# Stores of the bf16 weight copies moved from SyncE's queue to ScalarE's, the loads of copies two blocks behind, and another order of the last sums

**Profile.** How to read it: one execution, slowest core, us unless ns; L and a number is a source line. 1 busy time by engine, 2 the same in 40 slices (tenths; PEclk the granted TensorE clock), 3 DMA queues, 4 the chain that set the end, 5 groups by cost and what they waited for, 6 DMA issues and landing times.

```text
span 3186.3 us, 55120 instructions; the slowest of 8 cores (3165.2 to 3186.3 us)
## 1 busy us (share of the span) xinstructions
PE 3111.7 (98%) x17025; PEld 1497.0 (47%) x17025; DVE 1825.4 (57%) x2941; ACT 1598.7 (50%) x3445; POOL 715.0 (22%) x821
## 2 busy tenths in 40 slices
PE   6999999899999999999999999999999999999997
PEld 3544544445444454544445444454444445444453
DVE  3554554565655656556665655656556665556654
ACT  5545455265453654536455453654536455453652
POOL 1232112131222212222131222212222131222213
PEclk9999999999999999999999999999999999999999
DMA  9999878866676666768666676667667667676661
GB/s 188 200 190 207 200 199 217 225 207 217 196 219 197 190 187 189 213 194 230 193 170 212 189 228 192 193 184 201 202 205 227 173 183 215 192 229 192 175 201 67
DMA packets 311180, 628.57 MB, mean 197 GB/s; under 512 B 226544, under 2 KB 226800, under 8 KB 254320
## 3 DMA queue, kind: packets, MB, share of 16 engines
q1 hardware_dynamic: 299952, 559.24, 58.3%
q0 software_dynamic: 10944, 65.80, 12.7%
HBM read 576.48 MB, written 60.82 MB: 200 GB/s over the span
## 4 chain that ended last, share of the span: by engine, by line
PE 88%; DMA 9%; issue 1%; DVE 1%; ACT 1%; POOL 0%; SPq 0%; DVEq 0%; ACTq 0%; POOLq 0%
PE ps_PB L298 50%; PE ps_PB L310 32%; DMA s_wslot<-wblk 4%; DMA wsc<-s_wslot 3%; DMA s_wslot<-wsc 1%; PE ps_PB L462 1%; PE ps_PB L395 1%; PE ps_PB L369 1%; PE ps_PB L385 1%; PE ps_PB L387 1%; PE ps_PB L351 0%; PE ps_PB L353 0%; PE ps_PB L317 0%; DMA s_X<-x 0%; DVE s_A L905 0%
## 5 line engine op out<-in xcount | busy, mean ns | idle before, releaser
L298 PE MATMUL ps_PB<-s_hT,s_wslot 128*128 128x512 bf16 x6144 | 1370.9, 380 | 15.9 <-DMA s_wslot<-wsc 11.4
L298 PEld LDWEIGHTS ps_PB<-s_hT,s_wslot 128*128 128x128 bf16 x6144 | 592.9, 98 | 698.8 <-issue 21.8
L310 PE MATMUL ps_PB<-s_wslot,s_hT 128*128 128x512 bf16 x3072 | 692.3, 381 | 17.4 <-DMA s_wslot<-wblk 12.9
L310 PEld LDWEIGHTS ps_PB<-s_wslot,s_hT 128*128 128x128 bf16 x3072 | 296.6, 98 | 361.3 <-issue 25.3
L697 ACT ACTIVATE s_A<-ps_PB 128x512 f32<-128x512 f32 x128 | 76.4, 597 | 505.9 <-PE ps_PB L298 504.8
L1209 POOL TENSOR_TENSOR s_stat<-s_stat,s_neghalf 128x1 f32<-128x1 f32 (+2 forms) x275 | 275.1, 1000 | 46.0 <-POOL s_stat L1260 12.8
L945 DVE TENSOR_TENSOR s_Am<-ps_PB,s_trim 128x512 bf16<-128x512 f32 x128 | 82.4, 686 | 328.2 <-PE ps_PB L353 328.2
L310 PE MATMUL ps_PB<-s_wslot,s_vx 128*128 128x512 bf16 x1024 | 244.4, 382 | 5.3 <-DMA s_wslot<-wblk 4.1
L310 PE MATMUL ps_PB<-s_wslot,s_gz 128*128 128x512 bf16 x1024 | 225.6, 381 | 4.9 <-DMA s_wslot<-wsc 3.5
L298 PE MATMUL ps_PB<-s_gz,s_wslot 128*128 128x512 bf16 x1024 | 224.6, 379 | 0.0
L298 PE MATMUL ps_PB<-s_A,s_wslot 128*128 128x512 bf16 x1024 | 224.1, 379 | 0.0
(11 more groups left out here) (113 smaller groups left out, 3838.4 us busy)
## 6 DMA issues: line engine op xcount, KB each, us to landing
s_wslot<-wsc SPq DMA_DIRECT2D x358, 1024.0 KB, 6.7
s_X<-x SPq DMA_DIRECT2D x128, 512.0 KB, 8.1
s_wslot<-wblk POOLq DMA_DIRECT2D x58, 1024.0 KB, 24.3
y<-s_X SPq DMA_DIRECT2D x64, 512.0 KB, 11.0
wsc<-s_wslot SPq DMA_DIRECT2D x26, 1024.0 KB, 13.8
s_pT<-p POOLq DMA_DIRECT2D x16, 256.0 KB, 8.7
s_vx<-s_hx SPq DMA_TRANSPOSE x52, 5.3
s_KTr<-s_KF SPq DMA_TRANSPOSE x52, 4.1
```

The lines of the kernel that those rows point to most:

```text
L298: m = pe.matmul(PB[b][:, :], w[:, kc, cb * 128:(cb + 1) * 128], rhs[:, kc, :], start=kc == 0, stop=kc == 7)
L310: m = pe.matmul(PB[b][:, :], lhs[:, kc, tb * 128:(tb + 1) * 128], w[:, kc, :], start=kc == 0, stop=kc == 7)
```

**Timings so far.**

- time, median of 3 runs: 3204.37 us (3202.14 to 3217.41)
- the profiled execution's own time: 3187.79 us, span of its slowest core 3186.3 us
- TensorE busy: 98%, 17025 matmuls
- VectorE, ScalarE, GpSimd busy: 57%, 50%, 22%
- granted TensorE clock, by core: 0.993 to 0.996
- DMA: 628.57 MB, mean 197 GB/s; 26 stores of copies, 358 loads of copies, 58 casts

**Reference program.**

```python
h = rms_norm(x, g_pre)
u, v, z_a, q, f, inp, z_b, a_a, a_b = split(h @ w_in)         # nine products, 1024 columns each
y_a = (spatial_gating(gelu(u), gelu(v)) * silu(z_a)) @ w_branch_a
o = hgrn2_chunked(silu(q), 1 - forget, log(forget), inp)      # forget from f
y_b = (rms_norm(o) * silu(z_b)) @ w_branch_b
merged = sigmoid(a_a) * y_a + sigmoid(a_b) * y_b
x = x + rms_norm(merged @ w_out, g_post)
e = p @ w_ple
gate = sigmoid(x @ w_ple_gate + b_ple_gate)
x = x + rms_norm(e * gate, g_ple)
```

**Change tried.**

`store_w` moves from SyncE's program to ScalarE's: ScalarE issues each of the 26 stores on its own queue, at the first eviction of the block's product in most cases, and waits there until the cast has landed. On SyncE, in tiles 0 to 2, the load into a slot is issued two blocks later in program order than before (`LAG`). In tile 0 SyncE issues the loads of two gain vectors and of the next tile's x only when the product before has ended; the first cast waits for the second x group instead of the third. In the last part ScalarE squares a group before the next group's tanh, and VectorE's order is gate, product, then the preceding group's sum.

```diff
--- before.py
+++ after.py
@@ -22,6 +22,7 @@
 NB = TT // 128
 NBLK = 26
 NSLOT = 6
+LAG = 2
 NBANK = 8
 
 BLK_U, BLK_V, BLK_ZA, BLK_Q, BLK_F, BLK_INP, BLK_ZB, BLK_AA, BLK_AB = range(0, 18, 2)
@@ -647,6 +648,22 @@
                 act.wait_ge(s_scl, n_scaled(k))
                 act.copy(out=Sbf[c % 2][:, :], in_=Sst[:, :]).then_inc(s_sbf, 1)
 
+        def gate_tanh(g, tb):
+            for half in range(2):
+                evac_done(("WG", g, tb, half))
+                gt = tmp[half][:, :] if g + 1 < NT else gate(tb, half)
+                act.activation(out=gt, in_=gt, func=AF.Tanh, scale=0.5).then_inc(s_gt, 1)
+
+        def eg_square(g, tb):
+            evac_done(("PL", g, tb, 0))
+            evac_done(("PL", g, tb, 1))
+            if tb == 0:
+                act.wait_ge(s_wosq, 8 * (g + 1))
+            else:
+                act.wait_ge(s_egsq, 4 * g + tb)
+            act.activation(out=junk[:, :], in_=wk[tb % 2][:, :], func=AF.Square,
+                           scale=1.0 / 32.0, accum_out=st_wg(tb, 0)).then_inc(s_egsq, 1)
+
         def o_square(g, c):
             if 4 * g + c >= 2:
                 act.wait_ge(s_or, 4 * g + c - 1)
@@ -671,6 +688,13 @@
                                        func=AF.Square, scale=128.0 ** -0.5, accum_out=st_o(c, 0)[:, j:j + 1])
             m.then_inc(s_osq, 1)
 
+        def store_w(g, blk):
+            i = stream.index(blk, slot_start(g))
+            if is_stored(i):
+                act.wait_ge(d_wc[i % NSLOT], 16 * n_cast(i))
+                act.dma_start(out=wsc_d[blk],
+                              in_=wslot[i % NSLOT][:, :, :].rearrange("p a b -> p (a b)")).then_inc(d_ws[i % NSLOT], 16)
+
         x_square(0, 0)
         x_square(0, 1)
         ev_h(0, 0)
@@ -694,6 +718,8 @@
                     b = full(("F", g, j))
                     if old and j == 4:
                         act.wait_ge(s_gz, 4 * g)
+                    if j % 4 == 0:
+                        store_w(g, BLK_F + j // 4)
                     act.activation(out=A3[:, j, :], in_=PB[b][:, :], func=AF.Tanh, scale=-0.5).then_inc(s_evac[b], 1)
             for tb in range(NB):
                 if new:
@@ -701,12 +727,15 @@
                     logf(g, 2 * tb + 1)
                 if old:
                     wo_square(g - 1, tb)
+                if old and tb < 2:
+                    store_w(g, BLK_WO + tb)
                 if not new and tb == 2:
                     ev_x1(g - 1, 0)
                 if not new and tb >= 1:
                     x1_cast(g - 1, tb - 1)
             if old and new:
                 x1_cast(g - 1, 0)
+                store_w(g, BLK_INP)
             if new:
                 decays(g, 0)
                 if old:
@@ -722,6 +751,8 @@
                     ev_x1(g - 1, 1)
                     x1_cast(g - 1, 2)
                 ev_inp(g, 4)
+                if old:
+                    store_w(g, BLK_INP + 1)
                 ev_inp(g, 5)
                 ev_inp(g, 6)
                 if old:
@@ -733,34 +764,32 @@
                     last_decays(g)
             elif old:
                 ev_x1(g - 1, 1)
-            if old:
+            if old and new:
                 for tb in range(NB + 1):
                     if tb < NB:
-                        for half in range(2):
-                            evac_done(("WG", g - 1, tb, half))
-                            gt = tmp[half][:, :] if new else gate(tb, half)
-                            act.activation(out=gt, in_=gt, func=AF.Tanh, scale=0.5).then_inc(s_gt, 1)
-                    if tb == 0 and new:
+                        gate_tanh(g - 1, tb)
+                    if tb < 2:
+                        store_w(g, BLK_WG + tb)
+                    if tb == 0:
                         ev_x1(g - 1, 3)
                         last_decays(g)
-                    if tb == 0 and not new:
+                    if tb > 0:
+                        eg_square(g - 1, tb - 1)
+            if not new:
+                for tb in range(NB):
+                    gate_tanh(g - 1, tb)
+                    if tb == 0:
                         x1_cast(g - 1, 3)
                         ev_x1(g - 1, 2)
-                    if tb == 1 and not new:
+                    if tb == 1:
                         ev_x1(g - 1, 3)
-                    if tb > 0:
-                        evac_done(("PL", g - 1, tb - 1, 0))
-                        evac_done(("PL", g - 1, tb - 1, 1))
-                        if tb == 1:
-                            act.wait_ge(s_wosq, 8 * g)
-                        else:
-                            act.wait_ge(s_egsq, 4 * (g - 1) + tb - 1)
-                        act.activation(out=junk[:, :], in_=wk[(tb - 1) % 2][:, :], func=AF.Square,
-                                       scale=1.0 / 32.0, accum_out=st_wg(tb - 1, 0)).then_inc(s_egsq, 1)
+                    eg_square(g - 1, tb)
             if not new:
                 continue
             for j in range(8):
                 b = full(("Q", g, j))
+                if j % 4 == 0:
+                    store_w(g, BLK_Q + j // 4)
                 if j == 0:
                     act.wait_ge(s_KF, 4 * g + 4)
                 if j >= 4:
@@ -770,6 +799,8 @@
             for n in range(8):
                 half, tb = n // 4, n % 4
                 b = full(("ZB", g, tb, half))
+                if tb == 0:
+                    store_w(g, BLK_ZB + half)
                 act.activation(out=szb[:, tb, half * 512:(half + 1) * 512], in_=PB[b][:, :],
                                func=AF.Silu).then_inc(s_evac[b], 1)
                 if n == 1:
@@ -778,6 +809,8 @@
                     state_copy(g, 0)
             for j in range(8):
                 b = full(("ZA", g, j))
+                if j % 4 == 0:
+                    store_w(g, BLK_ZA + j // 4)
                 act.activation(out=gz[:, j, :], in_=PB[b][:, :], func=AF.Silu).then_inc(s_evac[b], 1)
                 if j == 0:
                     o_square(g, 0)
@@ -787,6 +820,8 @@
                     state_copy(g, 1)
             for j in range(8):
                 b = full(("U", g, j))
+                if j % 4 == 0:
+                    store_w(g, BLK_U + j // 4)
                 act.activation(out=gu[:, j, :], in_=PB[b][:, :], func=AF.Gelu).then_inc(s_evac[b], 1)
                 if j == 0:
                     o_square(g, 1)
@@ -797,6 +832,8 @@
             for tb in range(NB):
                 for half in range(2):
                     b = full(("V", g, tb, half))
+                    if tb == 0:
+                        store_w(g, BLK_V + half)
                     if half == 0 and tb == 0 and old:
                         act.wait_ge(s_y, 4 * g)
                     if half == 0 and tb >= 2:
@@ -811,17 +848,22 @@
                         state_copy(g, 3)
             for j in range(8):
                 b = full(("AA", g, j))
+                if j % 4 == 0:
+                    store_w(g, BLK_AA + j // 4)
                 act.activation(out=KF4[:, j, :, :], in_=by_chunk(PB[b][:, :]), func=AF.Tanh,
                                scale=0.5).then_inc(s_evac[b], 1)
                 if j == 0:
                     o_square(g, 3)
             for j in range(8):
                 b = full(("AB", g, j))
+                if j % 4 == 0:
+                    store_w(g, BLK_AB + j // 4)
                 act.activation(out=QF[:, j, :], in_=PB[b][:, :], func=AF.Tanh, scale=0.5).then_inc(s_evac[b], 1)
                 if nxt and j % 2 == 0:
                     x_square(g + 1, j // 2)
-            if nxt:
-                for tb in range(NB):
+            for tb in range(NB):
+                store_w(g, (BLK_WA, BLK_WA + 1, BLK_WB, BLK_WB + 1)[tb])
+                if nxt:
                     ev_h(g + 1, tb)
 
     @block.vector
@@ -1116,16 +1158,11 @@
                                                  scalar=st_wg(tb - 1, 2), in1=gple_b[:, :], op0=ALU.mult,
                                                  op1=ALU.mult).then_inc(s_eg2, 1)
             if not new:
-                last_gate(g - 1, 0)
-                last_gate(g - 1, 1)
-                last_product(g - 1, 0)
-                for tb in range(1, NB):
-                    if tb + 1 < NB:
-                        last_gate(g - 1, tb + 1)
+                for tb in range(NB):
+                    last_gate(g - 1, tb)
                     last_product(g - 1, tb)
-                    if tb + 1 < NB:
+                    if tb > 0:
                         last_sum(g - 1, tb - 1)
-                last_sum(g - 1, NB - 2)
                 evac_done(("PL", g - 1, NB - 1, 0))
                 evac_done(("PL", g - 1, NB - 1, 1))
                 dve.tensor_tensor(out=eg[NB - 1], in0=wk[(NB - 1) % 2][:, :], in1=gple_b[:, :],
@@ -1266,7 +1303,7 @@
 
         pool.wait_ge(s_cD, 3)
         first_x_rsqrt(0)
-        pool.wait_ge(d_x[2], 16)
+        pool.wait_ge(d_x[1], 16)
         cast_load(0)
         cast_load(1)
         first_x_rsqrt(1)
@@ -1361,11 +1398,6 @@
```

(18 more changed lines are left out.)

**Effect.** About level: a run takes 0.49% more time than it did.

The changed kernel took 3221.47 us (median of 9 runs) beside 3208.49 us of the kernel before (9 runs); the ratio is 1.0049, 95% interval 1.0029 to 1.0068. The change made the kernel slower by half a per cent, where 3184 us had been forecast.

What follows compares the result with a forecast made beforehand. TensorE was taken to bound the kernel, leaving idle time of the first three tiles and the tail to win: 11.35 + 5 + 2 + 1.5, about 20 us of 3204.4, so 3184 us, 8 in 10 between 3170 and 3200.

Steps and rivals of the forecast that it cites:

- TensorE bounds the kernel from the fourth tile on: From 1200 to 3000 us, in every tile from the fourth on, TensorE is always busy, so no change can show there.
- The wait ahead of the second AB block of tile 2: TensorE's idle time at 600.64 us, from SyncE's store and load chain; all 11.35 us were taken as won.
- the casts' waits: Six TensorE waits for casts after the head, 0.53 to 4.38 us; no gain taken, as the bytes are the same.
- The two other waits for copies: TensorE's other waits for loads of copies, 3.54 and 2.55 us; together 5 us were taken as won.
- The head: At the 8.51 us wait for the first cast, casts start one x tile earlier: perhaps 4 us, half given back.
- The tail: TensorE's waits of 1.11 and 1.18 us for bank releases; first product ahead of the second gate, worth 1 to 2 us.
- The counter-case: Tiles 0 to 2: stores slow the casts, ScalarE releases banks late; 20 us more lost, 3222 us; slower had chance 0.05.
- the case within 0.5%: Whole kernel: a time within 0.5% of the kernel before, chance 0.35.
- The likeliest case: Whole kernel: faster by over 0.5%, chance 0.60, from a summed gain of about 20 us.

**Why the forecast of 3184 us was wrong.**

The forecast was a gain of 20 us, chiefly from a TensorE wait of 11.35 us that a chain of store, load, store, load on SyncE had caused. The kernel became 0.49% slower (0.29 to 0.68%).

The main cause is that the stores moved from SyncE to ScalarE, and among them the first 16, of tiles 0 and 1 and of F and INP in tile 2. With the stores put back on SyncE, the head and tail edits kept and the lag removed, the ratio was 1.0000 (0.9989 to 1.0011); with all stores on ScalarE and everything else the same it was 1.0067 (1.0042 to 1.0092); with the first 16 alone on ScalarE 1.0050 (1.0033 to 1.0067). In us, by the mean span of the cores that kept a granted clock of 0.988 or more, over the kernel before: -0.2, 19.1 and 17.0. The lag is the second: alone, with the stores left on SyncE, it cost 14.1 us by that measure, so it is not enough to take back one of the two. They do not add up, as the kernel with both is no slower than the one with the moved stores alone (1.0049 and 1.0067).

Point by point:

- *TensorE bounds the kernel from the fourth tile on, and only tiles 0 to 2 and the tail can change.* Right. A core at full clock needs 2111.1 us from the landmark of tile 3 (ScalarE's first square of the next tile's x) to that of tile 14 in either kernel.
- *The wait ahead of the second AB block of tile 2 is won with all its 11.35 us.* The cause was read rightly and the wait did go, on every core. The step that failed is the word won. With only the last ten stores on ScalarE the wait was gone and a wait of 8 to 14 us for a cast of U stood in its place; with them on SyncE it was the other way round. In 480 to 550 us the freed queues moved 15.77 MB where SyncE's order had moved 11.87 MB, and the casts of that stretch took 31.1 us instead of 27.2 us to land, those of U 44.7 and 53.9 us instead of 30.4 and 37.7. SyncE's chain had rationed stores and loads in favour of the casts. The forecast listed the casts' waits and took them as fixed, since the bytes are the same; the same bytes earlier are not the same.
- *The two other waits for copies, 3.54 and 2.55 us, give 5 us together.* Wrong in sign, and the largest miss: the first of them, at WO in tile 2, grew to 16.5 to 20.1 us, and the second, at V, to as much as 5.7 us. ScalarE issues a store when the first product of the block is done. The forecast took that to be earlier than SyncE did. It is earlier where SyncE stood at a load, at the end of tile 2, and later wherever the block six places on is a cast: there SyncE stored at landing. The AB stores of tile 1 left at 370.20 and 378.89 us instead of from 337.44 us on; the second cast of F, which needs that slot, left at 395.34 us instead of by 383 us, and met the two loads of WO copies. GpSimd's waits for stores went from 0.7 to 44.8 us on the slowest core.
- *How far is that shown?* With only ScalarE's two AB stores of tile 1 issued some 20 us earlier, they landed in 4.0 instead of 16.6 us, the WO wait fell from 9.1 to 16.6 us to between 0 and 10.2, and the cores at full clock were 7.8 us behind the kernel before instead of 19.1. So two of the 26 stores, by their moment, carry 11 of the 19 us. The timed ratio, 1.0064, hides it, because in each of its runs two cores had a lower clock. The other way round, holding SyncE's stores, on SyncE's own queue, for the first product of the block cost 9.4 us (0.24%, 0.02 to 0.46%, in the time), with WO waits of 5.9 to 9.6 us: the moment by itself, without a second queue, is a cause of about half. What the remaining 8 us consist of is open. The stores' free run beside the loads is the candidate that is left, and it was not measured apart from the moment.
- *The lag was given no cost.* That term was put at nothing without a reason, and it failed. With the stores left on SyncE, the lag alone cost 14.1 us: V waited for its copies, 9.2 to 13.3 us in tile 1 and 12.1 to 14.9 us in tile 2. With the stores on ScalarE it costs nothing that was measured: with it 1.0049, without it 1.0067, the intervals overlapping. There it moves waits about: 16.5 to 20.1 us at WO with it, 9.1 to 16.6 us without, but 7.3 to 10.3 us at U with it, 10.6 to 14.1 us without.
- *A second loss that the forecast left out is the clock.* The matmuls behind a wait run at half clock for a while: 64 of WO took 16.28 us after a 16.46 us wait and take 13.97 us at full clock, eight of U 3.57 us instead of 1.89 us. So each of these waits costs some 2 us on top (an estimate from these rows); the change took one large wait away and added two.
- *The head gives 2 us net.* Tile 0 is 2.7 us shorter, and it is given back: with the head and tail edits alone the cores at full clock were 0.2 us faster, though the two ends win 5.4 us. The two traces with this head and the early stores on SyncE have 215.5 and 224.6 us from tile 0 to tile 1, where the later loads of x come, the kernel before 212.4 us. That these loads are the reason is not shown.
- *The tail gives 1 to 2 us.* The mechanism was right: both waits for the products, 1.11 and 1.18 us, are gone, and the stretch from the last landmark to the end fell from 283.7 to 281.0 us. It was sized a little low.
- *The counter-case was named:* stores beside the casts in the full stretch, and 20 us lost in tiles 0 to 2, giving 3222 us. That is what happened in kind, tiles 0 to 2 and stores beside casts, though not by ScalarE releasing banks late: TensorE's large waits all end with a transfer. That the 3221.47 us measured lie so near 3222 is partly luck, as the kernel before took 3208.49 us beside it, 4 us more than the forecast counted from: the loss was 13 us of medians, not 18. A loss of over 0.5% had got a chance of 5%; the measured 0.49% lies at the very edge of the case within 0.5%, which had 35%. The likeliest case had been summed from waits that vanish, without asking what the transfers set free would displace.

The Trainium skill, DMA: Bandwidth & Descriptors, section "Issuing engines are not separate DMA queues", says that transfers started by the scalar, sync or gpsimd engine run on the same 16 DMA engines and interleave, and that issuing from several engines saves only the time of issuing. By that, moving stores to ScalarE can change only their moment and their neighbours. This case agrees: the DMA share between 240 and 320 us is 1.02 before and 1.01 after, and the second WO load, beside casts that had left later, took 47.58 us instead of 31.64 us.

**To carry to other kernels.**

A queue that works in program order also rations traffic; before a transfer is moved to another queue, read for every one of them when the old queue issued it, not only for those in the chain at fault. A wait for a transfer that vanishes in a stretch where transfers are packed is not a gain until the next load due there is shown to land as early as before: sum the bytes ahead of each deadline, not the waits. A store that gates the reuse of a buffer belongs at the landing of the data, which may be long before their first use: here two stores moved 20 us forward gave back 11 us. And run each edit of a change alone: here the stores' move cost 19 us and the lag 14, and both together no more than the first.

**What the hardware showed unexpectedly.**

- In several executions, pairs of cores or one die had a granted clock of 0.81 for some 160 us while TensorE was busy, which put them some 15 to 28 us behind. With the first 16 stores on ScalarE, cores 0 to 3 did so from about 258 us on; with AB stored earlier, and with the last ten on ScalarE, cores 2 and 3 from about the same place; with SyncE's stores held, cores 4 and 5 from 609 us on. On each of these cores it began 7 to 10 us after a wait of TensorE had ended (5.0 to 12.9 us long), but the other cores had waits as long in the same place and kept their clock. In the kernel of the change, cores 0 to 3 had it in short pieces instead, 79 to 85 us in all behind 800 us. Core 0 with the first 16 stores on ScalarE (us, busy, clock, DMA share, GB/s), and core 5 of the same execution:

```profile
300.00:330.00 30.00, 29.73 (x169) 14.86 (x170) 8.62 (x17) 13.51 (x33) 2.46 (x3) 0.81 0.99 234
330.00:360.00 30.00, 29.73 (x183) 15.17 (x185) 14.48 (x32) 17.04 (x53) 5.79 (x8) 0.81 0.72 164
```

```profile
300.00:330.00 30.00, 30.00 (x222) 16.31 (x221) 11.14 (x27) 19.86 (x56) 4.95 (x6) 1.00 1.01 238
330.00:360.00 30.00, 30.00 (x202) 15.81 (x201) 20.04 (x40) 16.40 (x53) 6.70 (x13) 1.00 0.55 115
```

  Busy throughout, core 0 shows 169 matmuls where core 5 shows 222 (some records may be missing: the clock alone would give 180). Cores 0 to 3 then had no WO wait: being late, they found their copies landed. Of the executions compared here, as far as their clocks are on record, 15 of 20 with stores on ScalarE had cores at a mean clock of 0.987 or less, 3 of 7 with SyncE's stores held for the first product, and none of 29 with the stores on SyncE at their old moment (19 of the kernel before, nine with the new head and tail, one with the lag). So part of a timed ratio can be this clock, as with AB stored earlier: 1.0064, where the cores at full clock give 0.25%. What makes it fall no run here tells.
- A store of 1 MB landed in 4.0 us ahead of four casts and in 16.6 us beside them.
- A load of 1 MB in the same place took 31.64 us in one kernel and 47.58 us in the other. A duration read from the kernel before is the duration in that crowd.
